# Two weight pairs loaded mostly by GpSimd's queue, and the final vector in 16 loads

**Trace summary.** One profiled execution on the slowest core, in us unless ns is written; L12 is line 12 of the kernel. 1 busy time (PEld: TensorE's weight loads), 2 busy tenths in 40 slices (PEclk: granted clock), 3 DMA queues, 4 the chain that ended last, 5 costly groups with the idle time before them and its releaser, 6 DMA issues.

```text
span 363.7 us, 4214 instructions; the slowest of 8 cores (357.4 to 363.7 us)
## 1 busy us (share of the span) xinstructions
PE 326.9 (90%) x1670; PEld 221.0 (61%) x1670; DVE 190.9 (52%) x259; ACT 178.0 (49%) x220; POOL 10.6 (3%) x18
## 2 busy tenths in 40 slices
PE   8998999999899999999998979997989997666774
PEld 6988888888688888888877522356742331211232
DVE  2569799777888899798998541123201100000002
ACT  4684678486699898988869412213002110100002
POOL 0110310000000000000000010000000100000000
PEclk9999999999999999999999999999999999999998
DMA  7999999999999999999999999999999999999940
GB/s 207 316 329 341 334 340 321 361 308 343 343 333 339 342 341 341 341 334 328 345 338 329 350 345 318 343 343 344 335 341 332 342 335 343 347 338 341 331 167 34
DMA packets 17803, 117.17 MB, mean 322 GB/s; under 512 B 2132, under 2 KB 2772, under 8 KB 4216
## 3 DMA queue, kind: packets, MB, share of 16 engines
q1 hardware_dynamic: 17192, 116.42, 94.8%
q10 hardware_dynamic: 592, 0.49, 0.4%
HBM read 116.38 MB, written 0.26 MB: 321 GB/s over the span
## 4 chain that ended last, share of the span: by engine, by line
PE 69%; DMA 19%; DVE 5%; ACT 4%; issue 1%; SPq 1%; POOL 0%; DVEq 0%; ACTq 0%; POOLq 0%
PE ps L991 38%; PE ps L1034 13%; DMA w_raw<-in_weights 9%; DMA w_raw<-in_single_weights 7%; PE ps L1050 4%; DMA halo<-in_x_halo 3%; PE ps L1236 2%; PE ps L1272 2%; PE ps L1286 2%; PE ps L1012 2%; PE ps L1249 2%; DVE w_lo L634 2%; PE ps L1135 1%; PE ps L1097 1%; PE ps L1120 1%
## 5 line engine op out<-in xcount | busy, mean ns | idle before, releaser
L634 DVE SCALAR_TENSOR_TENSOR w_lo<-w_raw,head,w_hi 128x1024 fp32r<-128x1024 f32 x64 | 80.1, 1303 | 10.4 <-ACT w_hi L396 9.9
L396 ACT ACTIVATE w_hi<-w_raw,head 128x1024 fp32r<-128x1024 f32 (+1 forms) x64 | 70.1, 1139 | 8.8 <-PE ps L991 3.7
L1034 PE MATMUL ps<-w_raw,a_f 128*64 128x512 f32 x192 | 44.2, 599 | 7.7 <-DMA w_raw<-in_weights 7.4
L632 DVE TENSOR_TENSOR w_lo<-w_raw,w_hi 128x1024 fp32r<-128x1024 f32 x40 | 47.1, 1220 | 3.1 <-ACT w_hi L396 2.5
L396 ACT ACTIVATE w_hi<-w_raw 128x1024 fp32r<-128x1024 f32 x40 | 40.9, 1057 | 4.5 <-PE ps L991 4.5
L908 DVE SCALAR_TENSOR_TENSOR x_f<-ps,rstd_sq,x_f 128x512 f32<-128x512 f32 x1 | 0.8, 752 | 64.0 <-PE ps L1034 64.0
L1034 PEld LDWEIGHTS ps<-w_raw,a_f 128*64 128x64 f32 x192 | 12.7, 136 | 34.8 <-issue 21.9
L991 PE MATMUL ps<-w_hi,a_hi 128*128 128x512 f32 x96 | 30.3, 395 | 1.6 <-DVE a_lo L649 1.6
L1034 PE MATMUL ps<-w_raw,h_f 128*64 128x512 f32 x96 | 22.8, 601 | 8.3 <-DMA w_raw<-in_weights 8.3
L991 PE MATMUL ps<-w_hi,a_lo 128*128 128x512 f32 x96 | 29.8, 390 | 0.0
L991 PE MATMUL ps<-w_lo,a_hi 128*128 128x512 f32 x96 | 29.8, 389 | 0.0
(11 more groups left out here) (238 smaller groups left out, 455.9 us busy)
## 6 DMA issues: line engine op xcount, KB each, us to landing
w_raw<-in_weights SPq DMA_DIRECT2D x106, 1024.0 KB, 27.7
w_raw<-in_single_weights SPq DMA_DIRECT2D x5, 512.0 KB, 30.8
mem_t<-in_mem_t SPq DMA_DIRECT2D x2, 512.0 KB, 8.7
w_raw<-in_first_weights SPq DMA_DIRECT2D x2, 256.0 KB, 6.0
x<-in_x_block SPq DMA_DIRECT2D x1, 512.0 KB, 11.4
x_f<-x ACTq DMA_DIRECT2D x2, 128.0 KB, 8.4
consts<-in_tables SPq DMA_DIRECT2D x1, 129.5 KB, 15.8
halo<-in_x_halo SPq DMA_DIRECT2D x1, 128.0 KB, 12.3
```

The costliest lines, as they stand in the source:

```text
L396: act.activation(w_hi[:, s % HI_RING, columns], w_raw(c)[:, columns], ACT.Copy, scale=1.0 if g is None else gain(g, i)).then_inc(whi_ready, 1)
L632: dve.tensor_tensor(w_lo(c), w_raw(c), high, ALU.subtract).then_inc(wlo_ready, 1)
L634: dve.scalar_tensor_tensor(out=w_lo(c), in0=w_raw(c), scalar=gain(g, i), in1=high, op0=ALU.mult, op1=ALU.subtract).then_inc(wlo_ready, 1)
L1034: ins = pe.matmul(ps[n * OWN:(n + 1) * OWN, bank, :], lhs(i), w_raw(c)[:, n * HALF:(n + 1) * HALF], start=begins and i == 0, stop=ends and ...
```

**Timings so far.**

| what | value |
|---|---|
| time before, median of 3 runs | 365.74 us (363.67 to 367.77) |
| the profiled execution, its time and its span | 365.51 us, 363.7 us (core 2, the slowest) |
| spans of the other cores | 357.4 to 360.5 us |
| PE, DVE, ACT, POOL busy | 90%, 52%, 49%, 3% |
| moved by DMA | 117.17 MB, 322 GB/s in the mean |

**Computes.**

```python
def reference(x, mem, ...):
    for i in range(DEPTH):                        # DEPTH = 2
        h = rmsnorm(x, norm_mix_g[i])
        if i % 2 == 0: x = x + pool_mixer(h, pool_w[i // 2], pool_scale[i // 2])
        else:          x = x + sgu_mixer(h, sgu_w_in, ..., sgu_w_out)
        x = x + mem_attention(rmsnorm(x, norm_mem_g[i]), rmsnorm(mem, norm_memkv_g[i]), w_q, w_kv, w_o)
        x = x + squared_relu_mlp(rmsnorm(x, norm_ffn_g[i]), ffn_w1[i], ffn_w2[i])
    return rmsnorm(x, final_norm_g)               # the final vector
```

**Modification.** The pairs 30 and 38 are loaded in two pieces. Rows 0 to 119 are loaded from GpSimd's queue, and SyncE loads the other 8 rows. GpSimd also makes small loads of 2, 1 and 15 rows of 32 bytes into a tile `cursor` that nothing reads, one ahead of each of its pairs and one behind them, and waits for each. ScalarE waits for both pieces of a pair. The final vector, which was one load of one row, comes in 16 loads of 1, 2, ... 15 and 8 pieces of 32 bytes. The small tiles lie in one allocation, and the scratch for dynamic DMA grows from 256 to 1024.

```diff
@@ -111,8 +111,14 @@
 SLOTS, PLAN = ring_slots()
+BY_POOL = (30, 38)
+POOL_ROWS = P // 16 * 15
 N_MIX0, N_HALO, N_KV, N_MEM0, N_FFN0, N_SGU, N_MEM1, N_FFN1, N_FINAL = 0, 1, 2, 4, 5, 6, 7, 8, 9
 STATS = 11
+SMALLS = 8 + 1 + 3 * STATS + 4 * 2 + 1 + 4 * HEADS + 2 + 14 + 2
 ROOTS = ("mix0", "kv", "mem0", "ffn0", "sgu", "ln", "mem1", "ffn1", "final")
@@ -120,6 +126,9 @@
 
 X_POOL, X_ATT0, X_FFN0 = 2, 4, 6
 XF_SGU, XF_ATT1, XF_FFN1 = 2, 4, 6
+
+FINAL_PIECES = D // 8
+FINAL_LOADS = tuple((n * (n - 1) // 2, min(n * (n + 1) // 2, FINAL_PIECES)) for n in range(1, 17))
 
 PAIR_SUMS = ("mem1", "ffn1", "final")
 
@@ -137,6 +146,15 @@
 
     def new(name, shape, dt=F32):
         return at(region(4 * int(np.prod(shape[1:]))), name, shape, dt)
+
+    small_place, small_home = [0], new("small_home", [P, SMALLS])
+
+    def small(rows, *shape):
+
+        here = small_place[0]
+        small_place[0] += int(np.prod(shape))
+        a = small_home[0:rows, here:small_place[0]]
+        return a.rearrange("p (c n) -> p c n", n=shape[1]) if len(shape) == 2 else a
 
     KB = 1024
 
@@ -209,16 +227,18 @@
 
     rstd_diag, rstd_row = at(t + 26 * KB, "rstd_diag", [P, NT, P]), new("rstd_row", [P, NMEM])
     final_row = at(t + 8 * KB, "final_row", [1, D])
-    eps = new("eps", [P, 1])
-    ssq, sd, rstd = new("ssq", [P, STATS]), new("sd", [P, STATS]), new("rstd", [P, STATS])
+    cursor = small(16, 8)
+    eps = small(P, 1)
+    ssq, sd, rstd = small(P, STATS), small(P, STATS), small(P, STATS)
...
@@ -232,7 +252,7 @@
     first_half_loaded, first_high_ready = sem("first_half_loaded"), sem("first_high_ready")
     gains_loaded, ident_loaded, tables_loaded, x_loaded = sem("gains_loaded"), sem("ident_loaded"), sem("tables_loaded"), sem("x_loaded")
     rows_loaded, pairs_ready, sgu_loaded, final_ready = sem("rows_loaded"), sem("pairs_ready"), sem("sgu_loaded"), sem("final_ready")
-    final_loaded = sem("final_loaded")
+    final_loaded, cursor_moved, pool_loaded = sem("final_loaded"), sem("cursor_moved"), [sem(f"pool_loaded{i}") for i in range(len(BY_POOL))]
     scale_ready, ln_ready = sem("scale_ready"), sem("ln_ready")
     xf_loaded, out_stored = sem("xf_loaded"), sem("out_stored")
     whi_ready, wlo_ready, chunk_done = sem("whi_ready"), sem("wlo_ready"), sem("chunk_done")
@@ -344,6 +364,8 @@
                 if 2 * n in SINGLE:
                     chunk(2 * n)
                     chunk(2 * n + 1)
+                elif n in BY_POOL:
+                    sp.dma_start(raw_slots[slot][POOL_ROWS:P], d["weights"][n, POOL_ROWS:P]).then_inc(w_loaded[slot], 16)
                 else:
                     sp.dma_start(raw_slots[slot][:], d["weights"][n]).then_inc(w_loaded[slot], 16)
 
@@ -372,7 +394,8 @@
                     sp.dma_start(ws_raw[:], d["ws_t"]).then_inc(sgu_loaded, 16)
                 if first_behind(n, AT["v1", 0]):
 
-                    sp.dma_start(final_row[:], d["final_gain"]).then_inc(final_loaded, 16)
+                    for first, end in FINAL_LOADS:
+                        sp.dma_start(final_row[:, 8 * first:8 * end].rearrange("o (p c) -> o p c", c=8), d["final_gain"][:, first:end, 0:8]).then_inc(final_loaded, 16)
             sp.wait_ge(out_ready, 1)
             sp.dma_start(part(d["out"], 0), part(out_f[:], 0)).then_inc(out_stored, 16)
 
@@ -391,6 +414,8 @@
                     if s >= HI_RING:
                         act.wait_ge(chunk_done, SPLITS[s - HI_RING] + 1)
                     act.wait_ge(*loaded(c))
+                    if c // 2 in BY_POOL:
+                        act.wait_ge(pool_loaded[BY_POOL.index(c // 2)], 16)
                     g = ROW_GAIN[name]
                     columns = half(1) if c == 0 else slice(0, D)
                     act.activation(w_hi[:, s % HI_RING, columns], w_raw(c)[:, columns], ACT.Copy,
@@ -949,6 +974,18 @@
             pool.wait_ge(ln_ready, 2)
             row_folded(ln_bias_f, vec_rows[64:65, :], ln_ready, 2)
 
+            def move_cursor(i, engines):
+
+                pool.dma_start(cursor[0:engines, :], d["gains"][0:engines, 0:8]).then_inc(cursor_moved, 16)
+                pool.wait_ge(cursor_moved, 16 * (i + 1))
+
+            for i, n in enumerate(BY_POOL):
+                slot, taken, _ = PLAN[n]
+                move_cursor(i, 1 if i else 2)
+                pool.wait_ge(chunk_done, taken)
+                pool.dma_start(raw_slots[slot][0:POOL_ROWS], d["weights"][n, 0:POOL_ROWS]).then_inc(pool_loaded[i], 16)
+            move_cursor(len(BY_POOL), 15)
+
             pool.wait_ge(biases_ready, 2)
             for c in range(2):
                 pool.wait_ge(u_ready, c + 1)
@@ -956,7 +993,7 @@
 
             pool.wait_ge(u_bias_ready, 2)
             pool.wait_ge(gated_ready, 2)
-            pool.wait_ge(final_loaded, 16)
+            pool.wait_ge(final_loaded, 16 * len(FINAL_LOADS))
             row_folded(final_gain_f, final_row[:], final_ready, 0)
 
         @block.tensor
@@ -1396,9 +1433,11 @@
                "kv0": norm_memkv_g[0], "kv1": norm_memkv_g[1], "ffn0": norm_ffn_g[0], "ffn1": norm_ffn_g[1]}
     gains = np.ascontiguousarray(np.concatenate([np.asarray(gain_of[g]).reshape(KT, P) for g in GAINS]).T)
     x_rows = np.asarray(x)[0]
+    final_gain = np.zeros((1, FINAL_PIECES, 16), np.float32)
+    final_gain[:, :, 0:8] = np.asarray(final_norm_g).reshape(1, FINAL_PIECES, 8)
     same = {"mem_t": np.ascontiguousarray(np.asarray(mem)[0].T.reshape(2, FT, P, NMEM).transpose(0, 2, 1, 3)), "weights": weights, "single_weights": single_weights, "first_weights": first_weights, "ident": np.eye(P, dtype=np.float32), "gains": gains,
             "vec_rows": np.ascontiguousarray(np.stack([np.asarray(v).reshape(D) for v in (pool_scale, sgu_ln_g, sgu_ln_b)])),
-            "final_gain": np.ascontiguousarray(np.asarray(final_norm_g).reshape(1, D))}
+            "final_gain": final_gain}
     w_s, b_s = np.asarray(sgu_w_s)[0], np.asarray(sgu_b_s)[0]
     inputs = []
     for core in range(CORES):
@@ -1411,7 +1450,7 @@
             "tables": np.ascontiguousarray(np.concatenate([edges, mask, b_s[:, own].reshape(2, 2, OWN).transpose(0, 2, 1).reshape(P, 2)], axis=1)),
             "ws_t": np.ascontiguousarray(w_s[:, own][:, :, order].transpose(2, 0, 1))})
 
-    nc = bacc.Bacc("TRN2", target_bir_lowering=False, num_devices=CORES, dynamic_dma_scratch_size=256)
+    nc = bacc.Bacc("TRN2", target_bir_lowering=False, num_devices=CORES, dynamic_dma_scratch_size=1024)
     d = {name: nc.dram_tensor(f"in_{name}", a.shape, F32, kind="ExternalInput").ap() for name, a in inputs[0].items()}
     d["out"] = nc.dram_tensor("out", (P, HALF), F32, kind="ExternalOutput").ap()
     trunk_kernel(nc, d)
```

More of the change, by code:

```diff
@@ L211, in trunk_kernel @@
     final_row = at(t + 8 * KB, "final_row", [1, D])
-    eps = new("eps", [P, 1])
-    ssq, sd, rstd = new("ssq", [P, STATS]), new("sd", [P, STATS]), new("rstd", [P, STATS])
[L214 to L221, removed]
+    cursor = small(16, 8)
+    eps = small(P, 1)
+    ssq, sd, rstd = small(P, STATS), small(P, STATS), small(P, STATS)
+    mean_sq, root_0, root_t = small(P, 2), small(P, 2), small(P, 2)
+    rstd_own = small(P, 1)
+    rstd_sq = small(P, 2)
+    row_max, neg_max = small(P, HEADS), small(P, HEADS)
+    row_sum, r_sum = small(P, HEADS), small(P, HEADS)
+    ws_sums = small(P, 2)
+    bn, mv = small(P, 2, 6), small(P, 2)
+    sd_ln, r_ln = small(P, 1), small(P, 1)
+    assert small_place[0] == SMALLS
     assert place[0] <= nc.sbuf_usable_end, (place[0], nc.sbuf_usable_end)
```

**Effect.** The edit cost 1.8% of the run time.

The changed kernel takes 372.82 us (median of 6 executions, 372.05 to 374.69), the kernel before beside it 366.67 us (6 executions): the ratio is 1.0179, with a 95% interval of 1.0134 to 1.0224. It is slower by 1.8%, some 6.5 us. The ratios, and the medians over cores further down, leave out executions in which one die ran clearly longer than the other.

A forecast was written before the change was run, and what follows sets the result against it. The prediction took weight transfers, ended by one late DMA engine, to bound the kernel's end: 356.7 - 354.8 (354 plus 0.8 us given back), about 2 us less, from 365.7 to 363.5 us; forecast 363.4 us, between 360.0 and 366.5.

The forecast's parts named there:

- the kernel waits for weights at its end: Kernel end: the core waits for weights, not TensorE; only 7 us of computing follow the last landing at 356.74 us.
- The small loads of the cursor and the 128 pieces of the final vector add perhaps 0.5 us to each engine: DMA engines: cursor loads and the final vector's pieces add perhaps 0.5 us to each engine, an own estimate.
- If the spared engine is the late one: Kernel end: 120-row loads leave one DMA engine out, sparing about 5 us; if it ends last, about 2 us less.
- early landings by GpSimd cost nothing: Pairs loaded by GpSimd: their early landings cost nothing, since TensorE sets the pace there.
- The strongest way to the other side: Kernel end: spared engine is not the late one, which takes 0.3 us of rows, 0.5 to 1 us of small loads; about 367 us.

**Why the prediction was wrong.**

The prediction was 363.4 us, between 360.0 and 366.5; the kernel takes 372.82 us, 1.8% more than before. The main cause is SyncE's time to issue the final vector in 16 loads, 11.4 us instead of 0.3 us, at a point where, on cores with a lowered TensorE clock, nothing was left in flight. The DMA engines of the slowest core then stood idle for 11.8 us; all six cores of that execution with a lowered clock have such a hole, of 7.0 us or more, and the two at full clock have none. With only these loads put back to one, the hole is gone: DMA is busy for 0.97 to 1.00 of the time in 290 to 300 us on the four cores with a lowered clock, against 0.08 to 0.51 with the 16 loads. That kernel took 367.85 us, 1.0035 times the time before on its chip, not 1.0179, and its cores with the lowered clock took 364.85 us instead of the 369.35 us that they took with the whole change; those of the kernel before took 364.65 to 364.85 us. Those values come from two runs on two chips, each with the kernel before beside it.

Point by point:

- **That the kernel waits for weights at its end** held, but it was taken for all cores as core 2 of one execution showed it, with a mean clock of 0.996. The step left out that a core can lose its clock, which means here that its granted TensorE clock falls to 0.81 of full speed for some 160 us. On the slowest core of the changed kernel this lasts from about 108 to 268 us; TensorE falls behind, slots of the ring come free late, and SyncE once waits 22.3 us for one (1.4 us on a core at full clock). The kernel before loses clocks too: on one chip on two to four pairs of cores in every execution, and these cores took 3.45 us more than those at full clock (364.85 against 361.4).
- **"The small loads of the cursor and the 128 pieces of the final vector add perhaps 0.5 us to each engine"** is the step that failed. It priced the pieces on the 16 DMA engines that move them. Their price is on the queue that issues them: a median of 0.68 us for each of the 16 loads on the SyncE of the slowest core, which issues all the weights too. On cores at full clock that is hidden, since loads issued earlier are still running: with the 16 loads alone, such cores took 361.6 us against 361.7 us. The Trainium skill, in "DMA: Bandwidth & Descriptors", section "Issuing engines are not separate DMA queues", says that the time to initiate a DMA "is usually small relative to the DMA itself"; in this trace 16 loads of at most 480 bytes took 11.36 us to issue, and for loads as small as these the measurement decides.
- **"If the spared engine is the late one", 2 us less,** didn't come. With one load of the final vector and GpSimd's loads kept, cores at full clock took 1.45 us more than those of before (363.45 against 362.0), and the DMA share of the changed kernel's core 0 still tails off, 0.14 in 352 to 354 us and 0.07 in 354 to 356 us. Which engine is spared, and which is late, no row shows. The sum had a slip as well, too small to matter: 365.7 us less about 2 us is 363.7 us, where the prediction wrote 363.5 us and then forecast 363.4 us.
- **That early landings by GpSimd cost nothing** missed by about the same 1.45 us: while such a load runs, DMA moves 266 GB/s on core 0 of the changed kernel (96 to 104 us) instead of 350, and 418 GB/s for 4 us behind it. That doesn't make up for it: over 80 to 150 us, with both loads in it, that core moves 322 GB/s, before 341. It is not GpSimd's doing: the same 120 rows issued by SyncE dip to 229 GB/s.
- **The strongest way to the other side**, 367 us because the wrong engine is spared, named a loss of about 1 us. Losses of that size were measured, 1.3 to 1.95 us on cores at full clock with the loads on a second queue, but no row ties them to a spared engine, and they are the smaller part.

The hole of 11.8 us costs about 4.5 us and not 11.8, for a core with a lowered clock is not bound by DMA alone: with the single load put back, the chain of waits of such a core holds no DMA from 255 us to the end, only TensorE and what hangs on it. The cost is not one number: with GpSimd's rows cut into four loads per pair, or the split on SyncE's own queue, cores with a lowered clock took 1.65 and 3.0 us more than those of before (366.5 and 367.85 against 364.85).

What stays open:

- Whether loads like GpSimd's make the clock fall more often. On a chip on which the kernel before lost no clock in 27 executions, a pair of cores or more did in 4 of 11 with one pair loaded by GpSimd, in 3 of 6 with both on ScalarE's queue, in 2 of 10 with two later pairs by GpSimd, and in 1 of 11 with the 16 loads alone. That points to it. But three of those 4 and the 1 of 11 were deeper falls, to a mean of 0.81 to 0.88, which the kernel before shows too on other chips. On another chip it was 8 of 13 before and 9 of 10 with GpSimd's loads, which says little. So on the chip of the first comparison a more frequent fall may be part of the 1.8%: in the one execution of the kernel before whose cores are on record for it, none lost its clock.
- What makes the clock fall. That a rise of DMA above 400 GB/s is the trigger is refuted: the clock fell ahead of the rise in one run and held behind it in another.
- What the 16 loads cost a core with a lowered clock when the pairs 30 and 38 are loaded whole. Only two such cores were met, and they took 366.8 us, not more than the four of the kernel before on that chip, 368.15 us. With the split on SyncE's queue and no load by GpSimd, the hole was there. No trace of the kernel before shows a core with a lowered clock; that it has no hole there is taken from its times.

**What to carry to other kernels.**

Price a split of one small load into many on the queue that issues them, not on the engines that move the bytes: 16 small loads held the queue of the weights for 11.4 us. It follows, though no run here tried it, to put such loads on a queue that isn't feeding the critical stream, or at a point where that stream has plenty in flight on every core. And read more than one core: a change that is free on cores at full clock can be dear on those that run at 0.81, and the slowest core makes the time.

**What the runs showed of the hardware.**

- In the changed kernel's execution with a profile, a granted clock of 0.81 holds from about 108 to 268 us, on pairs of cores: cores 2 and 3 lost the full clock while 0 and 1 of the same die kept it. It is neither of the two levels, 1.2 and 2.4 GHz. The Trainium skill, "TensorE: Matmul & The Clock Gate", section "Seeing it yourself", tells of a peak-current limiter at 13/16, which is 0.8125 and agrees, and of the whole die being taken, which this trace doesn't show; the measurement decides. How often it comes differs by chip: in none of 27 executions of the kernel before on one, in 7 of 7 on another.
- While a load of 120 rows runs, from GpSimd's, ScalarE's or SyncE's queue, all DMA of its core together moves 229 to 268 GB/s for about 8 us, against some 340, though the DMA engines count as busy throughout (a share of 1.01 at 266 GB/s on core 0); behind it follow some microseconds at 356 to 426 GB/s. The loss is not made up in full: cores at full clock are 1.3 to 1.95 us later with one or two such loads on a second queue, and 3.3 us (364.7 against 361.4, 8 cores each) with two on SyncE's own.
